# Sum of squares formed one weight unit later, the first gate block scaled in place, and the first weight pieces issued on ScalarE's queue, in a hybrid decoder block

## The chip, the cores and the metric

The kernel runs on one core of one Trainium2 chip. The metric is the device time of one execution in microseconds, as the median of several runs. A profiled execution is a run of its own, with its own time.

## The reference

The block normalises x (512 tokens of 2048 channels), multiplies it by the wide matrix `w_in`, mixes tokens in two branches, merges them, and ends with a retrieval over 16384 experts. What the change touches is the very first product, the columns of `w_in` that give v:

```python
def rmsnorm(x, g):
    y = xf * lax.rsqrt(jnp.mean(xf * xf, axis=-1, keepdims=True) + EPS)
    return (y * g.astype(jnp.float32)).astype(x.dtype)
...
    h = rmsnorm(x, g_mix[l])
    a_u, a_v, b_q, b_k, b_v, b_r, b_alow, gate_a, gate_b = split_columns(h @ w_in[l])
    y_a = spatial_gating(gelu(a_u), gelu(a_v), w_s[l], b_s[l], ln_v_g[l], ln_v_b[l]) @ w_branch_a[l]
```

The factor 1/rms of a token is the same for all columns of its row of `h @ w_in`. So v can be computed from x times `g_mix` alone, and the factor applied to the product afterwards, just ahead of the Gelu.

## The kernel before, in words

All weights form one stream of 432 **units** of 1 MB (128 partitions by 2048 fp32). Every matrix is held as a high part (rounded) plus a low part (the rest), and a product is three matmuls: high by high, high by low, low by high. A unit passes through four engines, in two buffers ("slots", of `raw`, `high` and `low`) that alternate:

- SyncE (SP) issues the transfer into `raw` of a slot, once the low part that last used the slot is done (`low_done`).
- ScalarE (ACT) copies `raw` to `high` (`high_part`, L566). For unit n it first waits until TensorE has finished unit n-2 (`unit_done`).
- GpSimd (POOL) computes `low = raw - high` (`low_part`, L481).
- TensorE (PE) runs 48 matmuls of 128x512 (`block_unit`, L1714, for v), after the unit's low part.

I number units from 0. v has four column blocks of four units each: units 0 to 3 give block 0, units 4 to 7 block 1, and so on. Within a block the four token tiles accumulate in four PSUM banks (`bank0`, `bank1` and the two halves of `twin`); unit 4 may overwrite bank t only after ScalarE has read it (`evac[t]`).

The input side is `xt`, x transposed, of 16 tiles k. ScalarE makes `x_high` (`high_input`, L612) and VectorE (DVE) makes `x_low` from it (`low_input`, L1203), which reads two SBUF tensors. Unit 0 needs k 0 to 3, unit 1 k 4 to 7, unit 2 k 8 to 11, unit 3 k 12 to 15. Unit 0 is cut in four pieces (L606 high, L491 low, `first_unit` L1780 to L1782), so that TensorE can start after the first piece. xt comes as four transfers of 256 KB (k 0 to 3) and three of 1 MB (four k each).

The factor 1/rms goes this way: ScalarE squares `xt` (L649, into `xt_squares`, which lies in the memory of `xa`), VectorE sums over k (L1209, `sums_made`), TensorE sums over partitions with a few fp32 matmuls (L1791, L1793, `mix_summed`), ScalarE takes roots (L660, L661), VectorE reciprocals (L1212, L1213, `mix_ready`) and a scaling of `xt` for later (L1216). TensorE's sum stands between units 2 and 3. ScalarE then evacuates block 0 with `v_block(0)`: Gelu with the scale `norm_inv`, into `xa` (L644). VectorE takes statistics of `xa` (L1226).

Every engine runs its own program in the order in which it is written; a wait holds up all that stands behind it on that engine.

Of the kernel before, what the change touches and what calls it, by code (L numbers as in the profile page):

```python
# [27 lines left out]
ACT = mybir.ActivationFunctionType  # L28
# [5 lines left out]
TT = T // P  # L34
KT = D // P
BW = 512
NB = D // BW
# [74 lines left out]
@contextmanager  # L112
def repeat(eng, n, *counts):

    with eng.Fori(0, n) as i:
        starts = [(c.base, c.k, c.total) for c, _ in counts]
        for c, per in counts:
            c.base, c.k = i * per + (c.base + c.k), 0
        yield i
        for (c, per), (_, _, total) in zip(counts, starts):  # L120
            assert c.total - total == per, (c.total - total, per)
    for (c, per), (base, k, total) in zip(counts, starts):
        c.base, c.k, c.total = base + (k + n * per), 0, total + n * per
# [19 lines left out]
def program(nc, x, x_t, weights, g_mix, g_ffn, g_final, w_s_t, b_s, ln_g, ln_b, w_up, b_alpha, norm_g,  # L143
            keys_t, g_ffn_row, expert_u, expert_v, out):
    with ExitStack() as ctx:
# [14 lines left out]
        raw = at("raw", [P, 2, D], F32, room(16))  # L160
# [4 lines left out]
        xa = at("xa", [P, TT, D], F32, region_a)  # L165
# [34 lines left out]
        norm_inv = c("norm_inv", [P, TT])  # L200
# [120 lines left out]
        def sem(name):  # L321
            return ctx.enter_context(nc.semaphore(name))
# [23 lines left out]
        mix_rooted = sem("mix_rooted")  # L346
        mix_ready = sem("mix_ready")
        xt_scaled = sem("xt_scaled")
        small_in = sem("small_in")
        const_in = sem("const_in")  # L350
        keys_in = sem("keys_in")
# [79 lines left out]
        @block.sync  # L431
        def _(sp):
            unit = Count()
            unit.next()
            for k in range(4):
                cols = slice(k * BW, (k + 1) * BW)
                sp.dma_start(xt[:, k, :], x_t[:, k, :]).then_inc(xt_in[k], 16)
                sp.dma_start(raw[:, 0, cols], weights[0, :, cols]).then_inc(piece_in[k] if k < 3 else raw_in[0], 16)
            unit.next()
            sp.dma_start(raw[:, 1, :], weights[1]).then_inc(raw_in[1], 16)  # L440
            for g in range(1, 4):
                sp.dma_start(xt[:, 4 * g:4 * g + 4, :], x_t[:, 4 * g:4 * g + 4, :]).then_inc(xt_in[3 + g], 16)
            sp.wait_ge(low_done, unit.next() - 2)
            sp.dma_start(raw[:, 0, :], weights[2]).then_inc(raw_in[0], 16)
            with repeat(sp, (N_UNITS - 3) // 2, (unit, 2)) as i:
                for slot in (1, 0):
                    n = unit.next()
                    sp.wait_ge(low_done, n - 2)
                    src = weights[bass.ds(i * 2 + (4 - slot), 1)].rearrange("a p n -> (a p) n")
                    sp.dma_start(raw[:, slot, :], src).then_inc(raw_in[slot], 16)  # L450
# [97 lines left out]
        def _(act):  # L548
# [10 lines left out]
            def high_part(first=False):  # L559

                nonlocal slot
                n = unit.next()
                if not first:
                    act.wait_ge(unit_done, n - 2)
                act.wait_ge(raw_in[slot], slot_in[slot].next(16))
                nc.scalar.activation(high[:, slot, :], raw[:, slot, :], ACT.Copy).then_inc(high_done, 1)  # L566
                slot ^= 1

            def units(n):
                return [(unit, n), (slot_in[0], 8 * n), (slot_in[1], 8 * n)]  # L570
# [38 lines left out]
            def high_input(*ks):  # L609

                for k in ks:
                    nc.scalar.activation(x_high[:, :, k, :], by_tile(xt[:, k, :]), ACT.Copy,  # L612
                                         scale=gmix[:, k:k + 1]).then_inc(xh_done, 1)

            act.wait_ge(const_made, 1)
            load_sqrt()
            act.wait_ge(small_in, 16)
# [8 lines left out]
                first_high_part(k)  # L626
            slot = 1
            high_part(first=True)
            for g in range(1, 4):
                act.wait_ge(xt_in[3 + g], 16)  # L630
                high_input(*range(4 * g, 4 * g + 4))

# [4 lines left out]
            def v_block(nb):  # L637

                for t in range(TT):
                    if t < TT - 1:  # L640
                        act.wait_ge(acc_done, acc.next())
                    else:
                        act.wait_ge(unit_done, done.now())
                    nc.scalar.activation(xa[:, t, some(nb * BW, BW)], bank[t][:], ACT.Gelu,  # L644
                                         scale=norm_inv[:, t:t + 1]).then_inc(evac[t], 1)

            high_part()
            for g in range(4):
                nc.scalar.activation(xt_squares[:, 4 * g:4 * g + 4, :], xt[:, 4 * g:4 * g + 4, :],  # L649
                                     ACT.Square).then_inc(mix_squared, 1)  # L650
            high_part()
            for dst, src in ((ws[:], w_s_t),
                             (lng[:], ln_g.partition_broadcast(P)), (lnb[:], ln_b.partition_broadcast(P)),
                             (bs[:].rearrange("p g t -> p (g t)"), b_s.partition_broadcast(P)),
                             (gffn[:], g_ffn), (normg[:], norm_g), (balpha[:], b_alpha)):
                act.dma_start(dst, src).then_inc(const_in, 16)
            act.wait_ge(ms_done, 1)
            high_part()
            act.wait_ge(mix_summed, 1)
            nc.scalar.activation(norm_root[:], bank[5][:, 0:TT], ACT.Sqrt, bias=norm_ms[:, 0:1], scale=1.0 / D)  # L660
            nc.scalar.activation(inv_row, bank[4][:], ACT.Sqrt, bias=norm_ms[:, 0:1],  # L661
                                 scale=1.0 / D).then_inc(mix_rooted, 1)
            act.wait_ge(mix_ready, 1)
            done.next(4)
            v_block(0)
            high_part()
            with repeat(act, NB - 2, *units(4), (acc, 3), (done, 4)) as nb:
                for kg in range(4):
                    done.next()
                    if kg == 3:  # L670
                        v_block(nb + 1)
                    high_part()

# [475 lines left out]
        def _(dve):  # L1150
# [68 lines left out]

            read = [Count(AT["v"]["evac"][t]) for t in range(TT)]  # L1220

            def v_statistics(nb):

                for t in range(TT):
                    dve.wait_ge(evac[t], read[t].next())
                    ins = nc.vector.bn_stats(bn[:, t, some(nb, 1), :].rearrange("p a s -> p (a s)"),  # L1226
                                             xa[:, t, some(nb * BW, BW)])
                then(ins)

            with repeat(dve, NB - 1, (step, 1), *[(read[t], 1) for t in range(TT)]) as nb:  # L1230
                v_statistics(nb)
            low_input(*range(12))
            v_statistics(NB - 1)
            low_input(*range(12, KT))
# [436 lines left out]
        def _(pe):  # L1671
# [53 lines left out]
            def banks(n):  # L1725
                return [(free[b], n) for b in range(4)]
# [59 lines left out]
            first_unit()  # L1786
            block_unit(1, refill=0)
            block_unit(2, refill=0)
            pe.wait_ge(sums_made, 1)
            for t in range(TT):  # L1790
                nc.tensor.matmul(bank[5][:, t:t + 1], square_sums[:, t * P:(t + 1) * P], ones[:, 0:1], start=True,  # L1791
                                 stop=True)
            nc.tensor.matmul(bank[4][:], ones, square_sums[:], start=True, stop=True).then_inc(mix_summed, 1)  # L1793
            block_unit(3, refill=0)
            with repeat(pe, NB - 1, (unit, 4), *banks(1)):
                for kg in range(4):
                    block_unit(kg)
            pe.wait_ge(const_made, 1)
# [280 lines left out]
```

## Time and profile before

| what | value |
| --- | --- |
| median of 3 runs | 4250.44 us (4250.44 to 4251.18) |
| profiled execution, its own time | 4254.97 us |
| its span in the trace | 4253.2 us |
| mean granted TensorE clock | 0.997 |
| TensorE busy | 4217.6 us, 99% of the span |
| GpSimd, VectorE, ScalarE busy | 56%, 46%, 33% |

The span runs from the first to the last record of the trace; the 1.8 us between it and the execution's time lie outside of the records. All stretches of the profile are in microseconds from the start of the span.

### The profile page before, as it was taken

The page shows a single profiled execution, that of the slowest core. Times are in us where ns is not written, and L with a number is a line of the kernel's source. Part 1 is how long each engine was busy: PE and PEld are TensorE (multiplying, and loading weights), DVE is VectorE, ACT ScalarE, POOL GpSimd, SP SyncE. Part 2 cuts the span into 40 slices and gives each one's busy share as a digit, 9 for nine tenths or more (in the row PEclk, how much of TensorE's full clock was granted, in tenths as well). Part 3 has the DMA queues.
Part 4 walks back from the last instruction along what each step waited for, and adds up shares of the span by engine and source line. Part 5 has one row for each costly group of instructions (what it writes and reads, how often), then busy time and mean ns, then how long its engine had stood idle before and what let it go on. Part 6 is the DMA issues. An engine that isn't in the chain of part 4 may idle for free.

```text
span 4253.2 us, 52996 instructions
## 1 busy us (share of the span) xinstructions
PE 4217.6 (99%) x20339; PEld 3656.5 (86%) x20339; DVE 1941.7 (46%) x2505; ACT 1416.4 (33%) x1779; POOL 2362.4 (56%) x705
## 2 busy tenths in 40 slices
PE   8999999999999999999999999999999999999998
PEld 7888888877787888878999999999998888888887
DVE  4300035111112022128867666666635666666665
ACT  4322222233233122132245555555522222222223
POOL 4444443333333434433466666666667777777774
PEclk9999999999999999999999999999999999999999
DMA  4233322222223333322348888888887888878883
GB/s 178 90 122 121 123 96 89 90 79 80 87 89 132 122 111 119 109 79 89 118 158 301 315 321 311 318 298 321 312 299 307 324 321 312 334 314 322 321 324 128
DMA packets 202620, 859.78 MB, mean 202 GB/s; under 512 B 16880, under 2 KB 98864, under 8 KB 112432
## 3 DMA queue, kind: packets, MB, share of 16 engines
q1 hardware_dynamic: 63792, 458.26, 29.7%
q0 software_dynamic: 36864, 268.45, 15.7%
q10 hardware_dynamic: 101888, 132.23, 8.6%
q8 instruction: 27, 0.44, 0.0%
q14 instruction: 49, 0.40, 0.0%
HBM read 795.96 MB, written 62.91 MB: 202 GB/s over the span
## 4 chain that ended last, share of the span: by engine, by line
PE 96%; DVE 1%; ACT 1%; issue 0%; POOL 0%; DMA 0%; SPq 0%; ACTq 0%; DVEq 0%
PE bank L1690 17%; PE bank L1691 17%; PE bank L1692 17%; PE bank L1714 8%; PE twin L1714 8%; PE bank L2003 4%; PE bank L2001 4%; PE bank L1999 4%; PE twin L2003 4%; PE twin L2001 4%; PE twin L1999 4%; PE twin L1970 1%; PE twin L1692 1%; PE twin L1690 1%; PE twin L1691 1%
## 5 line engine op out<-in xcount | busy, mean ns | idle before, releaser
L481 POOL TENSOR_TENSOR low<-raw,high 128x2048 fp32r<-128x2048 f32 x432 | 2006.7, 4645 | 1779.7 <-ACT high L566 1779.0
L566 ACT ACTIVATE high<-raw 128x2048 fp32r<-128x2048 f32 x432 | 828.4, 1918 | 2364.5 <-PE bank L1692 1166.0
L1690 PE MATMUL bank<-x_high,high 128*128 128x384 f32 (+1 forms) x3696 | 1329.2, 360 | 2.7 <-POOL low L481 2.0
L1692 PE MATMUL bank<-x_high,low 128*128 128x384 f32 (+1 forms) x3696 | 1326.0, 359 | 0.0
L1691 PE MATMUL bank<-x_low,high 128*128 128x384 f32 (+1 forms) x3696 | 1325.9, 359 | 0.0
L1690 PEld LDWEIGHTS bank<-x_high,high 128*128 128x128 f32 x3696 | 694.4, 188 | 68.3 <-issue 3.4
L1692 PEld LDWEIGHTS bank<-x_high,low 128*128 128x128 f32 x3696 | 694.0, 188 | 64.3
L1691 PEld LDWEIGHTS bank<-x_low,high 128*128 128x128 f32 x3696 | 694.2, 188 | 63.4
L1566 DVE SCALAR_TENSOR_TENSOR fetched<-fetched,wide 128x2048 f32<-128x2048 f32 x128 | 289.9, 2276 | 44.2 <-DMA fetched<-expert_u,slot_i 44.2
L2003 PE MATMUL bank<-high,a_low 128*128 128x512 f32 x768 | 298.8, 389 | 0.0
L2001 PE MATMUL bank<-low,a_high 128*128 128x512 f32 x768 | 298.8, 389 | 0.0
L2001 PE MATMUL twin<-low,a_high 128*128 128x512 f32 x768 | 298.8, 389 | 0.0
L1999 PE MATMUL twin<-high,a_high 128*128 128x512 f32 x768 | 298.8, 389 | 0.0
L1999 PE MATMUL bank<-high,a_high 128*128 128x512 f32 x768 | 298.8, 389 | 0.0
L2003 PE MATMUL twin<-high,a_low 128*128 128x512 f32 x768 | 298.8, 389 | 0.0
L1578 DVE SCALAR_TENSOR_TENSOR wide<-fetched,slot_w,wide 128x2048 f32<-128x2048 f32 x127 | 297.9, 2345 | 1.5
L1538 DVE TENSOR_TENSOR hit<-iota,idx_t 128x512 f32<-128x512 f32 x96 | 149.8, 1560 | 282.2 <-ACT rows L971 282.1
L1643 DVE TENSOR_TENSOR xa<-bank,xa 128x512 f32<-128x512 f32 x192 | 131.9, 687 | 189.4 <-PE bank L2003 184.7
L1643 DVE TENSOR_TENSOR xa<-twin,xa 128x512 f32<-128x512 f32 x192 | 131.0, 686 | 176.9 <-PE twin L2003 176.9
L507 POOL DMA_INDIRECT fetched<-expert_v,slot_i x128 | 198.4, 1550 | 21.3 <-issue 11.6
L1714 PE MATMUL bank<-high,x_high 128*128 128x512 f32 x504 | 202.1, 401 | 1.1 <-DVE x_low L1203 0.6
L1714 PE MATMUL bank<-low,x_high 128*128 128x512 f32 x504 | 199.3, 395 | 0.0
(245 smaller groups left out, 4770.5 us busy)
## 6 DMA issues: line engine op xcount, KB each, us to landing
raw<-weights SPq DMA_DIRECT2D x432, 1024.0 KB
act_dram<-act_out ACTq DMA_DIRECT2D x128, 192.0 KB
retrieved_dram<-stage ACTq DMA_DIRECT2D x48, 512.0 KB
act_in<-act_dram ACTq DMA_DIRECT2D x32, 768.0 KB
gates_in<-retrieved_dram ACTq DMA_DIRECT2D x32, 768.0 KB
gates_dram<-sgu_act ACTq DMA_DIRECT2D x32, 256.0 KB, 2.0
gate_in<-gates_dram ACTq DMA_DIRECT2D x32, 256.0 KB, 2.6
xa<-x ACTq DMA_DIRECT2D x1, 4096.0 KB, 16.8
```

Source lines behind the costliest of these rows:

```text
L481: nc.gpsimd.tensor_tensor(low[:, slot, :], raw[:, slot, :], high[:, slot, :].bitcast(F32), ALU.subtract).then_inc(low_done, 1)
L566: nc.scalar.activation(high[:, slot, :], raw[:, slot, :], ACT.Copy).then_inc(high_done, 1)
L1566: nc.vector.scalar_tensor_tensor(out=where[:], in0=where[:], scalar=1.0, in1=wide[:], op0=ALU.mult, op1=ALU.mult, accum_out=slot_act[:, sl ...
L1578: nc.vector.scalar_tensor_tensor(out=wide[:], in0=where[:], scalar=w, in1=wide[:], op0=ALU.mult, op1=ALU.add).then_inc(rows_used, 1)
L1643: nc.vector.tensor_tensor(where, bank[b][:], where, ALU.add).then_inc(evac[b], 1)
L1690: nc.tensor.matmul(o, high[:, slot, w], x_high[:, 0:tiles, k, :], start=(k == 0), stop=False)
L1691: nc.tensor.matmul(o, high[:, slot, w], x_low[:, 0:tiles, k, :], start=False, stop=False)
L1692: ins = nc.tensor.matmul(o, low[:, slot, w], x_high[:, 0:tiles, k, :], start=False, stop=(k == KT - 1))
L1714: ins = nc.tensor.matmul(bank[t][:], left[:, t, k, :], right[:, slot, w], start=first, stop=last)
L1999: nc.tensor.matmul(bank[b][:], a_high[g][:, e, a_t], high[:, slot, w], start=(e == 0), stop=False)
L2001: nc.tensor.matmul(bank[b][:], a_high[g][:, e, a_t], low[:, slot, w], start=False, stop=False)
L2003: ins = nc.tensor.matmul(bank[b][:], a_low[g][:, e, a_t], high[:, slot, w], start=False, stop=(e == EG - 1))
```

## The change

Four things are edited.

1. The 256 KB pieces of unit 0's weights are issued by ScalarE, behind its first small transfer (`gmix`), and no longer by SyncE between the transfers of xt.
2. ScalarE makes unit 2's high part ahead of `x_high` 12 to 15, not behind them.
3. TensorE's sum over partitions stands behind unit 4, the first unit of v's second block.
4. ScalarE evacuates block 0 with a plain Copy, which needs no norm; it waits for `sums_made`, since `xa` and `xt_squares` share memory. After the roots it applies scale and Gelu to `xa` in place. VectorE's statistics of block 0 wait for these (`v_scaled`).

```diff
@@ SyncE
             for k in range(4):
-                cols = slice(k * BW, (k + 1) * BW)
                 sp.dma_start(xt[:, k, :], x_t[:, k, :]).then_inc(xt_in[k], 16)
-                sp.dma_start(raw[:, 0, cols], weights[0, :, cols]).then_inc(piece_in[k] if k < 3 else raw_in[0], 16)
@@ ScalarE
+            for k in range(4):
+                cols = slice(k * BW, (k + 1) * BW)
+                act.dma_start(raw[:, 0, cols], weights[0, :, cols]).then_inc(piece_in[k] if k < 3 else raw_in[0], 16)
             act.wait_ge(const_made, 1)
             load_sqrt()
...
-            for g in range(1, 4):
+            for g in range(1, 3):
                 act.wait_ge(xt_in[3 + g], 16)
                 high_input(*range(4 * g, 4 * g + 4))
...
             high_part()
+            act.wait_ge(xt_in[3 + 3], 16)
+            high_input(*range(12, KT))
             for g in range(4):
                 nc.scalar.activation(xt_squares[:, 4 * g:4 * g + 4, :], xt[:, 4 * g:4 * g + 4, :],
                                      ACT.Square).then_inc(mix_squared, 1)
...
+            high_part()
+            done.next(4)
+            act.wait_ge(sums_made, 1)
+            for t in range(TT):
+                if t < TT - 1:
+                    act.wait_ge(acc_done, acc.next())
+                else:
+                    act.wait_ge(unit_done, done.now())
+                nc.scalar.activation(xa[:, t, 0:BW], bank[t][:], ACT.Copy).then_inc(evac[t], 1)
+            high_part()
+            done.next()
+            high_part()
             act.wait_ge(ms_done, 1)
-            high_part()
             act.wait_ge(mix_summed, 1)
             nc.scalar.activation(norm_root[:], bank[5][:, 0:TT], ACT.Sqrt, bias=norm_ms[:, 0:1], scale=1.0 / D)
             nc.scalar.activation(inv_row, bank[4][:], ACT.Sqrt, bias=norm_ms[:, 0:1],
                                  scale=1.0 / D).then_inc(mix_rooted, 1)
+            done.next()
+            high_part()
             act.wait_ge(mix_ready, 1)
-            done.next(4)
-            v_block(0)
+            for t in range(TT):
+                act.wait_ge(evac[t], 2)
+                nc.scalar.activation(xa[:, t, 0:BW], xa[:, t, 0:BW], ACT.Gelu,
+                                     scale=norm_inv[:, t:t + 1]).then_inc(v_scaled, 1)
+            done.next()
             high_part()
-            with repeat(act, NB - 2, *units(4), (acc, 3), (done, 4)) as nb:
+            done.next()
+            v_block(1)
+            high_part()
+            with repeat(act, NB - 3, *units(4), (acc, 3), (done, 4)) as nb:
@@ VectorE: block 0's statistics wait for v_scaled instead of evac, outside of the loop
@@ TensorE
             block_unit(2, refill=0)
+            block_unit(3, refill=0)
+            block_unit(0)
             pe.wait_ge(sums_made, 1)
             for t in range(TT):
                 nc.tensor.matmul(bank[5][:, t:t + 1], square_sums[:, t * P:(t + 1) * P], ones[:, 0:1], start=True,
                                  stop=True)
             nc.tensor.matmul(bank[4][:], ones, square_sums[:], start=True, stop=True).then_inc(mix_summed, 1)
-            block_unit(3, refill=0)
-            with repeat(pe, NB - 1, (unit, 4), *banks(1)):
+            for kg in range(1, 4):
+                block_unit(kg)
+            with repeat(pe, NB - 2, (unit, 4), *banks(1)):
```

ScalarE's program at its start, before. Behind the transfer of `gmix` come a table load and a one-column square root, then `x_high` and `high` of the first k in turn.

```order
L601 DMA gmix<-g_mix 128x16
L585 ACT_TABLE_LOAD
L585 ACTIVATE norm_root<-ident 128x1 [waits const_made]
L612 ACTIVATE x_high<-xt,gmix 128x4x128 [waits xt_in0,small_in]
L606 ACTIVATE high<-raw 128x512 [waits piece_in0]
```

The same place in the changed kernel.

```order
L600 DMA gmix<-g_mix 128x16
L616 DMA raw<-weights 128x512 x4
L584 ACT_TABLE_LOAD
L584 ACTIVATE norm_root<-ident 128x1 [waits const_made]
L611 ACTIVATE x_high<-xt,gmix 128x4x128 [waits xt_in0,small_in]
L605 ACTIVATE high<-raw 128x512 [waits piece_in0]
```

Four transfer issues now stand ahead of the table load, and so ahead of the first `x_high`.

ScalarE from unit 1's high part (waits raw_in1) to the squares, before.

```order
L566 ACTIVATE high<-raw 128x2048 [waits raw_in1]
L612 ACTIVATE x_high<-xt,gmix 128x4x128 [waits xt_in4]
L612 ACTIVATE x_high<-xt,gmix 128x4x128 x3
L612 ACTIVATE x_high<-xt,gmix 128x4x128 [waits xt_in5]
L612 ACTIVATE x_high<-xt,gmix 128x4x128 x3
L612 ACTIVATE x_high<-xt,gmix 128x4x128 [waits xt_in6]
L612 ACTIVATE x_high<-xt,gmix 128x4x128 x3
L566 ACTIVATE high<-raw 128x2048 [waits raw_in0,unit_done]
L649 ACTIVATE xt_squares<-xt 128x2048 x4
```

The same stretch and its continuation up to the roots, in the changed kernel (the seven transfers of constants, which stand behind the second of the three high parts here, are left out).

```order
L565 ACTIVATE high<-raw 128x2048 [waits raw_in0,unit_done]
L611 ACTIVATE x_high<-xt,gmix 128x4x128 [waits xt_in6]
L611 ACTIVATE x_high<-xt,gmix 128x4x128 x3
L653 ACTIVATE xt_squares<-xt 128x2048 x4
L565 ACTIVATE high<-raw 128x2048 [waits raw_in1,unit_done]
...
L565 ACTIVATE high<-raw 128x2048 [waits raw_in0,unit_done]
L669 ACTIVATE xa<-bank 128x512 [waits acc_done,sums_made]
L669 ACTIVATE xa<-bank 128x512 [waits acc_done]
L669 ACTIVATE xa<-twin 128x512 [waits acc_done]
L669 ACTIVATE xa<-twin 128x512 [waits unit_done]
```

Unit 2's high part moved ahead of the last four `x_high`; the squares moved behind both; the four copies of block 0 stand behind unit 4's high part and wait for the sum of squares.

## Rows read from the trace of the kernel before

**Rows 1.** Page: busy time by engine, and the chain that ended last

```profile
PE 4217.6 (99%) x20339; PEld 3656.5 (86%) x20339; DVE 1941.7 (46%) x2505; ACT 1416.4 (33%) x1779; POOL 2362.4 (56%) x705
...
PE 96%; DVE 1%; ACT 1%; issue 0%; POOL 0%; DMA 0%; SPq 0%; ACTq 0%; DVEq 0%
```

**Rows 2.** Waits of TensorE, 0 to 80 us: total, times, longest

```profile
PE bank L1780 <- POOL low L491: 7.6, 1, 7.6
PE wide L1791 <- DVE sgu_sum L1209: 3.6, 1, 3.6
```

**Rows 3.** Timeline: start, duration, instruction, idle before; around unit 1's start

```profile
15.73 4.64 POOL L481 TENSOR_TENSOR low<-raw,high 128x2048 fp32r<-128x2048 f32 x1 [1.65 <-ACT high L566]
16.94 3.97 DVE L1203 SCALAR_TENSOR_TENSOR x_low<-xt,gmix,x_high 128x512 fp32r<-128x512 f32 x1 [4.02 <-ACT x_high L612]
20.08 0.39 PE L1782 MATMUL twin<-high,x_low 128*128 128x512 f32 x1
21.06 0.47 PE L1714 MATMUL bank<-high,x_high 128*128 128x512 f32 x1 [0.58 <-DVE x_low L1203]
```

**Rows 4.** Timeline around unit 2's start

```profile
16.94 11.26 DVE L1203 SCALAR_TENSOR_TENSOR x_low<-xt,gmix,x_high 128x512 fp32r<-128x512 f32 x12 [4.02 <-ACT x_high L612]
25.59 7.10 POOL L481 TENSOR_TENSOR low<-raw,high 128x2048 fp32r<-128x2048 f32 x1 [5.23 <-ACT high L566]
32.74 0.50 PE L1714 MATMUL bank<-high,x_high 128*128 128x512 f32 x1 [0.53 <-POOL low L481]
```

**Rows 5.** TensorE's timeline: sum over partitions, first matmul of units 4 and 5

```profile
43.57 0.39 PE L1714 MATMUL twin<-high,x_low 128*128 128x512 f32 x1
47.60 1.05 PE L1791 MATMUL wide<-vstage,sgu_sum 128*128 128x1 f32 x8 [3.65 <-DVE sgu_sum L1209]
48.52 1.75 PE L1793 MATMUL wide<-sgu_sum,vstage 128*128 128x512 f32 x2
62.00 0.39 PE L1714 MATMUL bank<-high,x_high 128*128 128x512 f32 x1
...
72.88 0.39 PE L1714 MATMUL bank<-high,x_high 128*128 128x512 f32 x1
```

**Rows 6.** Busy time of each engine by stretch, then granted clock, DMA share, GB/s

```profile
48.90:52.30 3.40, 3.40 (x8) 2.10 (x7) 1.12 (x2) 0.84 (x2) 2.70 (x2) 0.51 0.23 36
```

**Rows 7.** ScalarE's timeline, start to squares

```profile
1.09 0.39 ACTq L601 DMA_DIRECT2D gmix<-g_mix  x1
1.51 1.28 ACT L585 ACT_TABLE_LOAD   x1 [1.51 <-PEq L2072]
3.85 0.72 ACT L612 ACTIVATE x_high<-xt,gmix 128x512 fp32r<-128x512 f32 x1 [0.84 <-DMA gmix<-g_mix]
5.44 0.63 ACT L606 ACTIVATE high<-raw 128x512 fp32r<-128x512 f32 x1 [0.87 <-DMA raw<-weights]
...
13.73 1.92 ACT L566 ACTIVATE high<-raw 128x2048 fp32r<-128x2048 f32 x1 [1.82 <-DMA raw<-weights]
16.18 7.48 ACT L612 ACTIVATE x_high<-xt,gmix 128x512 fp32r<-128x512 f32 x12 [0.53 <-DMA xt<-x_t]
23.59 1.92 ACT L566 ACTIVATE high<-raw 128x2048 fp32r<-128x2048 f32 x1
25.42 7.30 ACT L649 ACTIVATE xt_squares<-xt 128x2048 f32<-128x2048 f32 x4
```

**Rows 8.** Stretches of the start: columns as in Rows 6

```profile
4.25:5.65 1.40, 0.00 (x0) 0.00 (x0) 0.75 (x1) 0.53 (x2) 0.00 (x0) 1.00 0.64 184
...
14.60:22.10 7.50, 6.92 (x31) 5.42 (x31) 5.16 (x3) 6.97 (x11) 4.64 (x1) 1.00 1.01 416
```

**Rows 9.** Timeline of VectorE: sum of squares over k

```profile
32.75 14.80 DVE L1209 TENSOR_REDUCE sgu_sum<-xt_squares 128x512 f32<-128x8192 f32 x1 [4.55 <-ACT xt_squares L649]
```

**Rows 10.** Two stretches around 16-row fp32 matmuls (L1835): clock is third last

```profile
755.40:758.80 3.40, 3.40 (x10) 2.60 (x9) 0.00 (x0) 3.21 (x6) 3.20 (x1) 0.50 0.03 7
898.00:910.00 12.00, 12.00 (x49) 8.77 (x48) 0.00 (x0) 6.11 (x7) 4.84 (x2) 1.00 0.25 87
```

More of the change, by code:

```diff
@@ L348, in program @@
         xt_scaled = sem("xt_scaled")
+        v_scaled = sem("v_scaled")
         small_in = sem("small_in")
@@ L670, in _ @@
                     if kg == 3:
-                        v_block(nb + 1)
+                        v_block(nb + 2)
                     high_part()
@@ L1220, in _, with v_statistics @@
             read = [Count(AT["v"]["evac"][t]) for t in range(TT)]
-            def v_statistics(nb):
+            def v_statistics(nb, first=False):
                 for t in range(TT):
-                    dve.wait_ge(evac[t], read[t].next())
+                    if first:
+                        read[t].next()
+                        dve.wait_ge(v_scaled, t + 1)
+                    else:
+                        dve.wait_ge(evac[t], read[t].next())
                     ins = nc.vector.bn_stats(bn[:, t, some(nb, 1), :].rearrange("p a s -> p (a s)"),
@@ L1228, in v_statistics @@
                 then(ins)
-            with repeat(dve, NB - 1, (step, 1), *[(read[t], 1) for t in range(TT)]) as nb:
-                v_statistics(nb)
+            v_statistics(0, first=True)
+            with repeat(dve, NB - 2, (step, 1), *[(read[t], 1) for t in range(TT)]) as nb:
+                v_statistics(nb + 1)
             low_input(*range(12))
```

## The prediction

> **What bounds the kernel now.** I read the page first. TensorE is busy 99% of the span and carries 96% of the chain that ended last [rows 1]. So time is won only where TensorE waits, runs at a lower clock, or does extra work, and a microsecond won early is kept as long as nothing later waits for something that did not move too. The change touches nothing behind v's blocks but the time at which VectorE takes statistics. Next I read TensorE's waits in the first 80 us [rows 2]: 7.6 us until the first weight piece is split, and 3.6 before the sum over partitions; the timeline marks 0.58 more before unit 1 and 0.53 before unit 2 [rows 3, 4]. Those 12.3 us are all that the change can reach, plus what the clock does after the long wait.
>
> Three of these waits need a second look.
>
> Unit 1: TensorE starts its last matmul of unit 0 at 20.08 and the first of unit 1 at 21.06 [rows 3]. At an even pace of 0.227 us (one unit is 72.88 - 62.00 = 10.88 us for 48 matmuls [rows 5]) it would have been 20.31, so 0.75 us are lost. GpSimd's low part ended at 20.37, but VectorE's first `x_low` began at 16.94 and took 3.97 us, until 20.91: it ended right after the GpSimd instruction that ran beside it. The other eleven of that run took (11.26 - 3.97) / 11 = 0.66 us each [rows 3, 4].
>
> Unit 2: its first matmul starts at 32.74, and unit 1's started at 21.06, so it was due at 21.06 + 10.88 = 31.94: 0.8 us lost, some 0.1 of it within unit 1. GpSimd's low part of unit 2 began at 25.59 and took 7.10 us, until 32.69, instead of 4.64 [rows 3, 4]. VectorE's run of `x_low` ended at 16.94 + 11.26 = 28.20, and 28.20 + 4.5 = 32.7: GpSimd got nothing done before VectorE's run was over.
>
> The sum: unit 2 ends at 43.57 + 0.23 = 43.80, the sum begins at 47.60, 3.80 us later, when VectorE's reduction is over (32.75 + 14.80 = 47.55) [rows 5, 9]. The sum's eight small matmuls take 0.92 us, until 48.52. [...]
>
> **The change part by part.** I follow one number: the start of unit 5, at 72.88 before [rows 5]. Behind it both kernels do the same work on TensorE. In the changed kernel it is: start of unit 1, plus four units of 10.88 (43.5), plus the small losses within unit 1 (0.1), plus 1.8 for the sum, plus any wait on the way.
>
> *First weight pieces on ScalarE's queue.* ScalarE issues four transfers ahead of its table load. One takes it 0.4 to 0.47 us (0.39, and 0.42 until the table load [rows 7]), so the table load moves from 1.51 to about 3.4 and ends at 4.7; with 0.2 for the root, the first `x_high` starts at 4.9 instead of 3.85, and the first high piece at 5.55 instead of 5.44 [rows 7]. So ScalarE allows TensorE to start at 7.7 instead of 7.6 (7.58 plus 0.11). That is the lower bound. The upper one: the first weight piece was second in one queue, and now shares the engines with the second piece of xt. If it must wait for one more 256 KB, at the 184 GB/s of that time this is 1.4 us [rows 8], and TensorE starts at 9.0. The DMA engines were busy only 0.64 of that stretch, so there is room for two queues side by side; I take 8.1, nearer to the lower bound. Unit 0 takes 20.31 - 7.58 = 12.73 us (part of it at the low clock of a cold start), so it ends at 20.8 (bounds 20.4 and 21.7).
>
> The other need of unit 1 is what set 21.06: unit 1's weights (its high part waited until 13.73 for them [rows 7]), GpSimd's low part behind that, and `x_low` 4 behind GpSimd. The bytes ahead of these weights are the same; if two queues fill the idle third of the early stretch they land earlier by up to 1 us or so, if not, at the same time. So this bound is 20.1 to 21.06. Unit 1 starts at 20.85 by my values: 0.2 won.
>
> [...]
>
> *Unit 2's high part ahead of `x_high` 12 to 15.* Before, ScalarE began it at 23.59, busy without a gap since 16.18 [rows 7]. Now the eight `x_high` end at 16.18 + 8 x 0.62 = 21.2, and the refill of `raw` decides. The first 1 MB of xt was in just before 16.18 (ScalarE had waited for it); behind it stand two more and the refill, 3.15 MB, at 416 GB/s [rows 8] 7.5 us: 23.6, and no later, since the high part of before shows no wait at 23.59. The high part then ends at 25.4, and `x_high` 12 is there at 26.0. VectorE's run, at 0.66 each from 20.91, is through with k 11 at 25.5. So a gap of about 0.5 us opens on VectorE just when GpSimd has its input. If GpSimd takes it, the low part runs alone, 25.5 + 4.6 = 30.1, and unit 2 (due at 20.85 + 10.98 = 31.8) does not wait: 0.7 won. If VectorE's run stays closed, the end remains 32.7 and 0.9 is lost against 31.8. I take the gap.
>
> The rows show which engine was there first and finished whole: GpSimd ahead of `x_low` 4, VectorE's run ahead of unit 2's low part. [...]
>
> What is late next: `x_low` 12 to 15 wait for GpSimd and end at 30.1 + 4 x 0.66 = 32.8, needed at 42.7 by unit 3. The squares start at 27.9 instead of 25.42 and end at 35.2; unit 3's high part stands behind them, so its low part ends at 35.2 + 1.9 + 4.65 = 41.8. It is needed at 42.7: hidden, with 0.9 us to spare. The reduction ends at 35.2 + 14.8 = 50.0, instead of 47.55.
>
> *Sum behind unit 4, copies instead of Gelu.* [...] Unit 4 is due at 53.6. Its bank 0 must be copied: the first copy starts at 50.0 and takes 0.7, so 50.7, 3 us to spare; the last is behind unit 3 itself at 53.6 and ends at 54.3, and bank 3 is wanted only three quarters of a unit later, at 61.7. Unit 5's high part stands behind that copy, and is followed by 4.6 us on GpSimd: 61, due at 64.4. The roots stand behind unit 6's high part and hold up nothing on TensorE; the four additional in-place passes on ScalarE (0.7 each and the same one table load) fall between the high parts of units 7 and 8, where it idles (33% busy). VectorE's statistics come some 20 us later, with nothing behind them until block 3. These cost nothing. If the first copy came after 53.6, TensorE would wait there.
>
> *Sum.* Unit 5 starts at 20.85 + 43.5 + 0.1 + 1.8 = 66.3 instead of 72.88: 6.6 us won. Against the profiled execution's own 4254.97 this gives 4248.4; its span of 4253.2 would be 4246.6. The median of the runs shown is 4.5 us under the profiled execution, so for the runs I take 4250.44 - 6.6 = 4243.8.
>
> **The rivals.**
> 1. *Late first piece* (9.0 start, rates as before). Unit 1 starts at 21.7, 0.9 later than I say: 4244.7. For it: eight transfers now compete for the first microseconds; against: idle DMA engines there [rows 8].
> 2. *The clock falls at the sum all the same.* The eight one-column matmuls and the fp32 ones are 1.8 us of light work. At 755.4 the clock fell to half for 3.4 us without any long wait, behind 16-row fp32 matmuls; in a later stretch with the same instructions it held [rows 10]. So a fall costs 1.7: 4245.5. The same chance works on the later places, where everything is shifted by 6.6 us: a fall more or less is 1.7 either way.
> 3. *GpSimd stays locked out* by VectorE's run: 0.9 lost at unit 2, and all later margins are smaller: 4244.7.
> 4. *Only the stall moves.* The copies wait for the reduction; if it ended after 53 instead of 50.0, TensorE would stand in front of unit 4, and behind it the clock could fall again (1.7). From an end at about 58 the whole gain is gone, and at 67 the kernel is slower by 8.5. It needs squares 3 us late to begin, 8 us to matter. For it: the reduction is already 2.5 us later, and squares stand behind unit 2's transfer; against: that transfer would have to come at 31 instead of 23.6. It gives 4250 and more.
> 5. *More than I say.* If two queues bring everything 1 us sooner and a later fall of the clock (1.7) drops out, 9 us or more are won: 4241.4 or less.
>
> **How the numbers follow.** About 0.2%, 8.5 us, is what a measurement of this kernel can tell from no change. Forecast 0.55; rival 1 0.10, rival 2 0.14, rival 3 0.07, rival 4 0.04, rival 5 0.10. The likeliest case gives 4243.8; its own bounds (start 7.7 to 9.0, early landings or none) make it 4243.3 to 4244.7. The range reaches to rivals 2 and 5: 4241.5 to 4246.5, which leaves rival 4 and the tail of 5 out. Faster by over 0.2% means under 4241.9: rival 5 alone, 0.10 and a little of chance, 0.12. Slower by over 0.2% is a part of rival 4, 0.03. The rest, 0.85, is within 0.2%.
>
> **What would show it.** In the profile after: no wait of TensorE for `sgu_sum`, and unit 3's matmuls directly behind unit 2's; clock 1.00 from 12 to beyond 70; first matmul between 7.7 and 9.0; low part of unit 2 in 4.6 us, not 7; the sum's eight small and two fp32 matmuls at about 64.4, in 1.8 us; unit 5 at 66.3. The forecast is wrong if TensorE waits for ScalarE in front of unit 4, if unit 3 waits for its low part (0.9 us to spare), or if a stretch at half clock shows anywhere that had none.

## The result, and the profile after

| | median, us | runs |
| --- | --- | --- |
| before | 4253.53 | 22 |
| changed | 4247.97 (lowest 4246.44) | 22 |
| ratio | 0.9986, interval 0.9980 to 0.9992 | |

One run of each kernel was far slower than all others (4664.65 and 8910.31 us) and is not in the ratio. The kernel got 5.6 us faster, 0.14% (by the interval, 3.4 to 8.5 us). The forecast was 6.6 us less, but 4243.8 as the time, with a range of 4241.5 to 4246.5; the time lies outside of it. A saving near the forecast is still no sign that the steps were right: one large step was wrong, and a gain that I had not foreseen stood against it.

The profiled execution took 4248.56 us. The span of the changed kernel, and TensorE's four largest groups of waits in it (total, times, longest):

```profile
span 4246.8 us, 52966 instructions
```

```profile
PE bank L1808 <- POOL low L490: 9.1, 2, 8.9
PE wide L1762 <- DVE x_low L1209: 4.5, 3, 2.7
PE bank L1742 <- DVE x_low L1226: 2.6, 1, 2.6
PE bank L1718 <- POOL low L480: 2.0, 4, 1.0
```

The wait of 3.6 us for the sum is gone. But the first wait has grown from 7.6 to 8.9, and a new one of 2.6 stands before unit 1, where 0.6 stood [rows 2, 3]. ScalarE's timeline shows where they come from:

```profile
1.51 2.21 ACTq L616 DMA_DIRECT2D raw<-weights  x4
3.75 1.28 ACT L584 ACT_TABLE_LOAD   x1 [3.75 <-issue]
...
6.79 0.63 ACT L605 ACTIVATE high<-raw 128x512 fp32r<-128x512 f32 x1 [0.93 <-DMA raw<-weights]
...
10.91 0.63 ACT L605 ACTIVATE high<-raw 128x512 fp32r<-128x512 f32 x1 [2.88 <-DMA raw<-weights]
...
14.28 0.63 ACT L605 ACTIVATE high<-raw 128x512 fp32r<-128x512 f32 x1 [2.12 <-DMA raw<-weights]
...
17.41 0.63 ACT L605 ACTIVATE high<-raw 128x512 fp32r<-128x512 f32 x1 [1.89 <-DMA raw<-weights]
17.95 1.90 ACT L565 ACTIVATE high<-raw 128x2048 fp32r<-128x2048 f32 x1
```

Every piece of unit 0 is awaited. They come 3 to 4 us apart; the last one landed at 17.39, its high part starts at 17.41. Unit 1's weights, issued behind the pieces, had landed before it, at 14.65, but their high part stands behind that of the last piece in ScalarE's program: it starts at 17.95 (before: 13.73 [rows 7]) and waits for no transfer. The low part and the first `x_low` of unit 1 follow one after the other, and TensorE last:

```profile
19.93 4.58 POOL L480 TENSOR_TENSOR low<-raw,high 128x2048 fp32r<-128x2048 f32 x1 [0.51 <-ACT high L565]
25.20 0.47 PE L1742 MATMUL bank<-high,x_high 128*128 128x512 f32 x1 [2.64 <-DVE x_low L1226]
```

So unit 1 starts at 25.20, not at 20.85 (or 21.06, as before), 4.1 us later than before, as its high part was 4.2 us later. Behind this wait the clock falls to its lower level (third number from the end), and at the new place of the sum it does not:

```profile
26.20:29.60 3.40, 3.40 (x9) 2.62 (x8) 3.40 (x4) 3.40 (x5) 2.01 (x1) 0.50 0.66 280
62.00:72.20 10.20, 10.20 (x49) 8.24 (x49) 0.00 (x0) 1.72 (x2) 4.61 (x1) 1.00 0.31 103
```

The sum on TensorE, in the changed kernel's timeline:

```profile
70.45 0.95 PE L1821 MATMUL wide<-vstage,sgu_sum 128*128 128x1 f32 x8
71.25 1.10 PE L1823 MATMUL wide<-sgu_sum,vstage 128*128 128x512 f32 x2
71.79 0.80 PE L1742 MATMUL bank<-high,x_high 128*128 128x512 f32 x1
72.43 0.40 PE L1742 MATMUL bank<-low,x_high 128*128 128x512 f32 x1
```

The first matmul of unit 5 is recorded from 71.79, overlapping the sum. I count it by the second, at 72.43, less one pace of 0.23: 72.20, and in all kernels with the sum at this place likewise. Before it was 72.88 [rows 5]. So only 0.7 us of the 6.4 between the two spans are won where the change was made. Matched matmul by matmul, the two traces differ by 0.7 us at unit 5, by 2.0 behind 760 us (the kernel before had a half-clock stretch at 755.4, this one has none) and by 6.4 from 2820 on. The last step is this place in the kernel before, on ScalarE and on TensorE:

```profile
2807.89 1.92 ACT L566 ACTIVATE high<-raw 128x2048 fp32r<-128x2048 f32 x1 [8.65 <-issue]
```

```profile
2810.90 0.34 PE L1692 MATMUL bank<-x_high,low 128*128 128x384 f32 x1
2814.11 1.22 PE L1970 MATMUL twin<-rows,hit 128*128 128x256 f32 x4 [2.87 <-ACT rows L971]
2815.13 0.52 PE L1690 MATMUL bank<-x_high,high 128*128 128x384 f32 x1
```

ScalarE stands idle for 8.65 us, and "issue" means that no awaited event explains it; the same instruction of the changed kernel, one step of the expert phase, stands behind 3.3 us. TensorE waits 2.87 us for it and then runs at half clock (0.51 granted from 2813.6 to 2817; these matmuls then start every 0.32 us instead of 0.17). I had read these 2.9 us in the waits of before and taken them for something that the change leaves alone.

### The profile page after: what moved, and what is told of

Same layout as the page of the kernel before. It is cut to its first block, busy times and chain, and to the rows that moved or that the text cites. A ratio compares the mean times of both kernels' runs of the same rounds, so it can differ in the third digit from the quotient of the medians.

```text
span 4246.8 us, 52966 instructions
## 1 busy us (share of the span) xinstructions
PE 4214.3 (99%) x20339; PEld 3654.5 (86%) x20339; DVE 1951.2 (46%) x2505; ACT 1418.1 (33%) x1783; POOL 2359.7 (56%) x705
## 4 chain that ended last, share of the span: by engine, by line
PE 97%; DVE 1%; ACT 1%; DMA 0%; POOL 0%; issue 0%; ACTq 0%; DVEq 0%
PE bank L1718 17%; PE bank L1720 17%; PE bank L1719 17%; PE bank L1742 8%; PE twin L1742 8%; PE bank L2034 4%; PE bank L2030 4%; PE bank L2032 4%; PE twin L2034 4%; PE twin L2030 4%; PE twin L2032 4%; PE twin L2001 1%; PE twin L1719 1%; PE twin L1718 1%; PE twin L1720 1%; PE wide L1916 0%
```

## The experiments

Two questions: what the second queue did, and what a change in the first 80 us has to do with 2811 us. All ratios are against the kernel before, which was timed beside each group of experiments (medians 4253.3 and 4253.4). Differences between two changed kernels are differences of their medians.

**The pieces back on SyncE's queue** (edits 2 to 4 kept).

```diff
+                sp.dma_start(raw[:, 0, cols], weights[0, :, cols]).then_inc(piece_in[k] if k < 3 else raw_in[0], 16)
...
-                act.dma_start(raw[:, 0, cols], weights[0, :, cols]).then_inc(piece_in[k] if k < 3 else raw_in[0], 16)
```

> The changed kernel with the four 256 KB weight pieces back on SyncE's queue, in turn with xt (edit 1 undone, edits 2 to 4 kept). Theory Q: the second queue is what held the pieces back (the last high piece came at 17.4 us instead of 11.3), so here TensorE starts at 7.6, unit 1 at 20.4 to 21.1, unit 2 without a wait, no half clock in the first 80 us, and unit 5 at 66 to 67 instead of 72.2. The time is 5 to 6 us under the changed kernel, about 4242. Rival R: the late pieces were this one run's DMA, or follow from the order on ScalarE; then unit 5 stays near 72 and the time near 4248.

Measured 4242.11, ratio 0.9971 (0.9960 to 0.9982): 5.9 us under the changed kernel, 11.2 under the kernel before. Its timeline has the sum at 63.87 instead of 70.45 and unit 5's first matmul, counted as above, at 65.6 (the second is at 65.86):

```profile
63.87 0.95 PE L1820 MATMUL wide<-vstage,sgu_sum 128*128 128x1 f32 x8
64.68 1.10 PE L1822 MATMUL wide<-sgu_sum,vstage 128*128 128x512 f32 x2
```

This is the start that I had forecast for the change (unit 5 at 66.3), and 0.7 us better. The theory that the queue is to blame holds. But 11.2 us is 4 more than the 7.3 that the start gives.

**The queue alone**, on the kernel before (edit 1, as in the change's diff).

> The kernel before with edit 1 alone: the pieces on ScalarE's queue. Theory Q: unit 1 starts near 25, 4 us later than before; unit 2's low part comes later too, and the sum's wait (its reduction hangs on xt and the squares) is partly shared, so unit 5 starts 2 to 6 us later than 72.9; the time is 2 to 6 us over the kernel before. Rival R (the queue is harmless): within 1 us of before.

Measured 4251.21, ratio 0.9994 (0.9985 to 1.0003). That is 2.1 us under the kernel before, with an interval that takes in no change: neither the loss of 2 to 6 us nor a result within 1 us. By the trace the start is slower, though less than I said: TensorE starts at 9.1, waits 1.6 us before unit 1, which starts at 23.43 (expected near 25), and the sum's wait is 3.0 instead of 3.6, so that unit 5 comes 1.7 us later than in the first trace. And the wait of 2.9 us at 2811 is missing here too, though this kernel changes nothing but who issues four transfers. A loss of about 2 us at the start and a gain of about 4 later make up these 2.1 us.

**Sum and copies alone** (edits 3 and 4; edit 2 undone as well; the diff is against the first experiment's kernel).

```diff
-            for g in range(1, 3):
+            for g in range(1, 4):
...
-            act.wait_ge(xt_in[3 + 3], 16)
-            high_input(*range(12, KT))
```

> Edits 3 and 4 alone (sum behind unit 4, copies, in-place Gelu); pieces on SyncE, and unit 2's high part behind all x_high as before. Theory: unit 1 at 21.06 and unit 2 at 32.7 as before, no wait for the sum, no half clock behind it; unit 5 at 67.2 to 67.5; the time some 5.5 us under before, and 0.7 to 1 over the run that has edit 2 as well. Rival: edit 2 is worth nothing, since GpSimd remains locked out behind VectorE's run; then both are equal.

Measured 4242.36, ratio 0.9973 (0.9962 to 0.9984): 10.9 us under the kernel before, twice the 5.5 expected. By its trace unit 5 starts at 66.5 (expected 67.2 to 67.5), and the wait at 2811 is missing here too. Against the run with edit 2 the difference is 0.25 us, less than these runs can tell. The mechanism of edit 2 is there all the same. GpSimd's low part of unit 2 with edit 2, and VectorE's `x_low` around it:

```profile
24.70 4.63 POOL L482 TENSOR_TENSOR low<-raw,high 128x2048 fp32r<-128x2048 f32 x1 [5.25 <-ACT high L567]
```

```profile
16.05 8.60 DVE L1225 SCALAR_TENSOR_TENSOR x_low<-xt,gmix,x_high 128x512 fp32r<-128x512 f32 x8 [4.02 <-ACT x_high L613]
25.27 6.60 DVE L1225 SCALAR_TENSOR_TENSOR x_low<-xt,gmix,x_high 128x512 fp32r<-128x512 f32 x4 [0.63 <-ACT x_high L613]
```

and without it:

```profile
24.76 7.10 POOL L482 TENSOR_TENSOR low<-raw,high 128x2048 fp32r<-128x2048 f32 x1 [5.25 <-ACT high L567]
```

With the gap of 0.63 us in VectorE's run GpSimd goes in and needs 4.63 us; the next `x_low` then waits behind it. Without the gap it takes 7.10, as before [rows 4]. That ends at 31.86, and unit 2 starts at 31.98, at TensorE's even pace, so hardly anything is lost. This hangs on the run: here unit 2's high part started at 22.76, 0.8 us sooner than in the first trace, where unit 2 was late; of the five traces with the old order, three have a wait of 0.5 us there and two none. The 0.8 us between the two traces at unit 5 lie before unit 1 already (20.35 and 21.11): in the one TensorE's first matmuls start every 0.43 us up to 11.1 us and every 0.23 from there on, in the other up to 12.7. In all ten traces this step in the pace lies between 10.7 and 13.7 us, and at 11.3 and 10.7 in the two of the kernel before. The column of the granted clock shows 1.00 on both sides of it (the kernel before, 7.5 to 11.3 and 11.3 to 20.4), so that the "low clock of a cold start" in the prediction is my reading of the pace.

**The kernel before once more**, with a profile.

> The kernel before once more, unchanged, with a profile. The first two traces differ by 0.7 us up to unit 5 and by 5.7 us behind it, in places that the change does not touch: a half-clock stretch at 755 us, and at 2811 us a wait of 2.9 us behind a pause of ScalarE that no wait explains, followed by a half-clock stretch. Theory L (chance of a run): they lie elsewhere or are missing in this trace, and the span differs from 4253.2 by 1.5 us or more. Rival C (they belong to the program's code, which the change shifted): they stand at the same places again, span 4253 within 1.

One run, 4250.28 us, span 4248.6. Both theories get a part. The half-clock stretch at 755 us is missing, so that one is chance of a run. But the wait at 2811 is there again, 2.1 us, behind the same pause of ScalarE:

```profile
2802.93 1.92 ACT L566 ACTIVATE high<-raw 128x2048 fp32r<-128x2048 f32 x1 [7.84 <-issue]
```

So it was in both traces of this code and in none of the four with other code. A third place differs by chance too: TensorE's three waits for `x_low` between 1500 and 1890 us add up to 4.5 us in the first trace and in six others, and 2.9 in this one and in those of the first two experiments.

**Four instructions that do nothing.**

```diff
+            for _ in range(4):
+                act.sem_inc(pad, 1)
             act.wait_ge(ms_done, 1)
             high_part()
```

> The kernel before with four increments of a semaphore that nothing reads, in ScalarE's program behind the constants' transfers. They do no work; all ScalarE code behind them lies four instructions later, as in the run with the queue alone. Both traces of the kernel before have a pause of ScalarE near 2803 us that no wait explains, a wait of TensorE of 2.1 to 2.9 us behind it and a half-clock stretch; none of the traces with changed code has it. Theory P (place of the code): the pause is gone here, and the time is 3 to 4.5 us under the kernel before, about 4249. Rival N (it belongs to the timing of the first 80 us, or is chance): the pause is there, the time within 1 us of before.

Measured 4249.44, ratio 0.9988 (0.9979 to 0.9997): 4.0 us under the kernel before, for four increments that nobody reads. Its slowest run (4249.81) is faster than the fastest of the 32 runs of the kernel before (4250.43). The same instruction as above no longer stands behind a pause:

```profile
2801.87 1.92 ACT L567 ACTIVATE high<-raw 128x2048 fp32r<-128x2048 f32 x1 [3.33 <-PE bank L1695]
```

The trace counts the transfers that bring code. In 12 us around this place (2798 to 2810 us) the row of queue q14 in the DMA view is, for the kernel before and for the one with the pad:

```profile
q14 instruction: 3, 0.02, 0.5%
```

```profile
q14 instruction: 2, 0.02, 0.3%
```

A third code transfer comes at this place of the loop, in the kernel before alone. The number by itself does not make the pause: the loop's passes start 141 us apart, and the kernel before has this additional transfer in the two passes ahead too (2524.9 and 2665.6), without a pause. What is new at the third is the time of the transfer ahead of it. It starts 5.4 us behind the first one of the pass (2806.3 and 2800.9), and 2.1 in the pass ahead (2660.1 and 2658.0). ScalarE goes on 1.6 us after this late transfer starts, in both traces of the kernel before (2806.32 and 2807.89; 2801.36 and 2802.93). In the kernel with four increments it is late as well (4.8 us behind the first, at 2804.8), but there ScalarE's `high` had started at 2801.87, ahead of it. So what fits all traces is that the place of the code decides whether ScalarE needs the late transfer at once. That ScalarE waits for it is inferred from these times, since the trace doesn't name the engine of a code transfer; why it is late there, no run shows.

**The pause brought back.**

```diff
+            for _ in range(121):
+                act.sem_inc(pad, 1)
             act.wait_ge(const_in, 16 * N_CONST)
```

Without the pad, ScalarE's code behind this place lies 7 instructions later than in the kernel before; with it, 7 + 121 = 128 later. Queue q14's code transfers are of 8 KB (49 and 0.40 MB in the kernel before); that 128 instructions are the length of one was my estimate, and no run shows it.

> The run with the pieces on SyncE (edits 2 to 4) and 121 unread increments in ScalarE's program, in an idle stretch of it at 152 us. [...] Theory P: the pause near 2790 us comes back, with 2 to 3 us of waiting on TensorE and a half-clock stretch, and the time is 3 to 4.5 us over the same kernel without the pad (4242.1), about 4246. Rival N: no pause, 4242 to 4243.

Measured 4245.35, ratio 0.9979 (0.9970 to 0.9988), 3.2 us over the same kernel without the pad. All 11 runs are slower than all 7 without the pad. The pause is back at the place that was named, with three code transfers in its 12 us (two in the kernel without the pad), and ScalarE goes on 1.6 us after the second of them, which starts at 2798.74:

```profile
2800.32 1.92 ACT L568 ACTIVATE high<-raw 128x2048 fp32r<-128x2048 f32 x1 [9.05 <-issue]
```

```profile
PE twin L2003 <- ACT rows L996: 3.3, 1, 3.3
```

```profile
2805.70:2812.50 6.80, 5.97 (x20) 5.97 (x21) 5.45 (x6) 5.41 (x13) 6.50 (x3) 0.51 0.67 245
```

The clock stays at its lower level for 6.8 us here, instead of 3.4. This trace is of the slowest of the 11 runs, so its price is more than the median's. The pad itself stands at 152 us, where it hides (TensorE has no new wait there). So it is the place of the code that makes the pause: shifts of 4 and 7 instructions took it away, one of 128 brought it back. That it returns with every 128 is not shown.

**The large transfers held back** until the pieces have landed.

```diff
             unit.next()
+            sp.wait_ge(raw_in[0], 16)
             sp.dma_start(raw[:, 1, :], weights[1]).then_inc(raw_in[1], 16)
```

> The changed kernel, but SyncE issues unit 1's weights and the three large xt transfers only when all four weight pieces have landed. What was held back then lands later: unit 1 starts at 22.5 to 24, still before the 25 of the changed kernel; the time 1 to 3 us under it, about 4246. Rival (something else slows the pieces): they still come every 3 us, and the time goes up.

Measured 4245.46, ratio 0.9981 (0.9972 to 0.9990), 2.5 us under the changed kernel. The high parts start at 6.33, 9.88, 11.22 and 12.37, the last two hardly waiting for a transfer, and unit 1 at 23.93. So the large transfers had held the pieces. The time and unit 1's start are as expected, the last piece is 1.4 us later than I said: against the small xt transfers alone, the second piece is still late.

**The large transfers cut into 256 KB**, so that all packets are of 2 KB.

```diff
-            sp.dma_start(raw[:, 1, :], weights[1]).then_inc(raw_in[1], 16)
+            for k in range(4):
+                cols = slice(k * BW, (k + 1) * BW)
+                sp.dma_start(raw[:, 1, cols], weights[1, :, cols]).then_inc(cut_in if k < 3 else raw_in[1], 16)
             for g in range(1, 4):
-                sp.dma_start(xt[:, 4 * g:4 * g + 4, :], x_t[:, 4 * g:4 * g + 4, :]).then_inc(xt_in[3 + g], 16)
+                for k in range(4 * g, 4 * g + 4):
+                    sp.dma_start(xt[:, k, :], x_t[:, k, :]).then_inc(xt_in[3 + g], 16)
```

> The changed kernel with SyncE's unit 1 weights and large xt transfers each cut into four of 256 KB, so that all packets of both queues are 2 KB. 
Measured 4244.14, ratio 0.9977 (0.9967 to 0.9986), 3.8 us under the changed kernel. (ScalarE's waits follow the cut, which is not shown in the diff.) The bytes are the same; the rows of the other queue are smaller, and SyncE needs until 14.6 us to issue them instead of 7.5. The later issues are hardly what helped: SyncE had issued all of unit 1's weights by 8.3 us, and they landed from 10.93 to 15.41, so its queue always had work. The high parts start at 6.78, 11.08, 12.69 and 14.03: from the second on every 1.3 to 1.6 us, as expected, against 3.1 to 3.4 in the changed kernel; the second is as late as there, so that the last comes at 14.0 instead of the expected 11 to 12.5, and unit 1 at 22.79 instead of 21 to 22. Packets and MB of both queues in the changed kernel from 10 to 13 us:

```profile
q1 hardware_dynamic: 149, 1.02, 80.9%
q10 hardware_dynamic: 138, 0.25, 22.4%
```

The queues take nearly equal numbers of packets, 149 and 138, and so SyncE's, with its 8 KB rows, moves four times as much. With 2 KB rows on both sides, in this experiment from 8 to 10 us, the numbers are equal again, and so are the bytes:

```profile
q10 hardware_dynamic: 160, 0.30, 54.2%
q1 hardware_dynamic: 163, 0.30, 44.0%
```

From 13 to 17 us in the changed kernel ScalarE's queue still has 49 of its 512 piece packets to go (64 packets with the 4-byte ones), while SyncE's moves 224 with them: by then they are a rest that trickles in, until the last piece has landed at 17.39. Why the second piece is late by a further 2 us in both variants, I can't say; which of the 16 engines was behind the trace doesn't show.

The second queue did not fill the idle third of the early stretch either. From 5 to 8 us the one queue of the kernel before took 409 packets (0.75 MB), the two queues of the changed kernel 425 together (0.83 MB), where one queue takes 530 packets (1.71 MB) from 8 to 12.

## Why the prediction was wrong

- **The level.** I took the change's saving from 4250.44, the median of three runs. Over 22 runs the same kernel has 4253.53, and its runs, but for the one far off, spread from 4250.44 to 4258.16. With that base the 6.6 us give 4246.9, and the range would have been 4244.6 to 4249.6. The range knew only the uncertainty of the saving, not that of its base, though the profiled execution's 4254.97 stood beside it. But with the right base 4247.97 would have been inside by luck, since the loss of the queue and the gain from the pause nearly cancel. With the wrong base and the start as I had forecast it, the time was 4242.11, and inside the stated range too, again because the base was 3.1 us too low and the gain of 4.0 was missing.
- **First weight pieces on ScalarE's queue.** This is the failed step. I let the second queue delay the first piece alone, by at most one more 256 KB, took "Unit 0 takes 20.31 - 7.58 = 12.73 us" as unchanged, and took the other need of unit 1 from its own weights ("The bytes ahead of these weights are the same"). For the first piece the bound held (first matmul at 8.93; bound 9.0).

  The other three came late: once SyncE no longer issues the pieces in between, its queue has 4 MB in 8 KB packets beside them, issued between 2.7 and 7.5 us, and the two queues took nearly equal numbers of packets (149 and 138 from 10 to 13 us). Unit 0 took 13.5 us. Unit 1's own weights landed at 14.65, 0.9 later than before, and that was not what held it: unit 1 had to wait for the last piece by way of ScalarE: high part at 17.95 instead of 13.73, TensorE at 25.20 where I had 20.85. These 4.35 us and a half-clock stretch behind the new wait (3.4 us, worth about 1.7) are the way from 66.3 to 72.2 at unit 5; such a stretch "that had none" was one of my own signs of being wrong.

  I asked what lies ahead of the pieces in time and not what can now run beside them. For the start of unit 1 I allowed nothing later than 21.7, and it came at 25.20. The price was 5.9 us by the medians with edits 2 to 4 beside it, and 1.8 without them (4251.21 against 4249.44, neither with the pause), where part of the delay falls into the wait for the sum.
- **Sum behind unit 4, copies instead of Gelu.** Right, in size too. From unit 2's start to unit 5's are 40.1 us before (32.74 to 72.88) and 34.5 with edits 3 and 4 alone (31.98 to 66.46): 5.7 us, forecast 5.5. By medians it is 4249.44 - 4242.36 = 7.1 us (against the kernel with the four idle instructions, which has no pause either), with chance of the start and of the later places in it. The 3.8 us of waiting and the 1.7 of clock are gone; the sum costs 72.20 - 70.45 = 1.75 us, forecast 1.8. Both terms of the forecast are worked out from the trace of before: 1.7 is what 3.40 us at a granted clock of 0.51 cost [rows 6], and 1.8 is left of the 14.40 us from 47.60 to 62.00 [rows 5] without these 1.7 and the 10.88 of unit 3. In none of the six profiles with the sum behind unit 4 did the clock fall there (rival 2). With the pieces back on SyncE's queue the reduction ends at 49.4 (forecast 50.0) and unit 4 starts at 63.87 - 10.88 = 53.0 without a wait: rival 4 did not come.
- **Unit 2's high part earlier.** The mechanism came as described, to the length of the low part (4.63 us) and the gap (0.63; I had 0.5). Its worth on TensorE, 0.7, could not be measured: the kernel without it was slower by 0.25 us in the median, and in its trace nothing was lost at unit 2. Both traces fit what I had read from the rows, that the one that is there first finishes first: with the gap of 0.63 us GpSimd's low part took 4.63 us, and the four `x_low` that then waited took 6.60 together instead of 0.66 each; without a gap GpSimd needed 7.10 us, so that it stayed out for the rest of VectorE's run of `x_low`, and not for one of them.
- **"Behind it both kernels do the same work on TensorE."** True of the work, not of the time. ScalarE's program became longer ahead of the expert phase, and with it went a pause of ScalarE, by all signs in code loading, that had cost 4.0 us in the median. I had this wait in view and dismissed it, since no edit touched its lines.
- **The sum.** By medians: 4.0 for the place of the code, 7.1 for edits 3 and 4, 0.25 for edit 2, less 5.9 for the queue: 5.5 us. These terms are steps from one kernel to the next, so that they must add up to the measured 5.6 and do not confirm each other; each ratio's interval is 2.5 to 5 us to either side. The forecast of 6.6 came near by luck: the queue was taken for a gain of 0.2 and cost 5.9, the pause was worth 4.0 and was not in the forecast, and edits 3 and 4 came out 1.6 higher by medians.

The kernel with edits 2 to 4 alone, 4242.11 us, beats both: 11.2 us under the kernel before, 0.3%.

## What to carry to other kernels

Here the four transfers that moved to another queue got no lane of their own: they stood beside everything that the first queue could now issue earlier, and from 10 to 13 us their queue, with packets of 2 KB, moved 0.25 MB against 1.02 MB in 8 KB packets. Ask what will be in flight at the same time, not only what stood ahead. When a change in one place moves the time in another where no data or wait connects them, compare the traces instruction by instruction and pad the program with idle instructions before you credit the change. And take the base of a forecast from as many runs as its range is meant to be narrow.

## What the runs showed of the hardware that I had not expected

- Queue q14 brings code in transfers of 8 KB (49 and 0.40 MB in the kernel before), and one of them seems to hold up ScalarE. At the start of the loop pass at 2800 us one comes late behind the one ahead of it, in all ten traces (4.7 to 5.7 us). Where the code lies so that ScalarE seems to need it at once, ScalarE stands still for about 5 us more (8.65 us idle instead of 3.3). Four instructions more removed this, 128 against the kernel before brought it back. The price is 2.1 to 3.3 us of waiting on TensorE and a stretch at half clock behind it, 4.0 and 3.2 us by the medians.
- In two stretches of these traces two queues took packets in nearly equal numbers: 149 and 138 with rows of 8 and 2 KB (changed kernel, 10 to 13 us), 163 and 160 with 2 KB on both (the last experiment, 8 to 10 us).
- The half-clock stretches are partly chance: the one near 755 us (3.40 us at 0.50 [rows 10]), without a long wait before it, was in one of two profiles of the kernel before, and in two of the eight others. So are the start, where TensorE goes from a matmul every 0.43 us to one every 0.23 at 10.7 to 13.7 us, and the waits for `x_low` up to 1885 us (4.5 or 2.9 us in total). These are sources of the 6 to 8 us over which equal runs of the kernel before spread.
